# First model's up-projection: two pairs of slots over the scaled residual, ahead of the norm

### What is the reference?

```python
x = x + merged @ w_out[l]
h = rms_norm(x, norm_ffn[l])            # x * rsqrt(mean(x*x) + 1e-6) * norm_ffn[l]
ff_g, ff_u = jnp.split(h @ ffn_up[l], 2, axis=-1)
ff_g = causal_dwconv(ff_g, ffn_conv_w[l], ffn_conv_b[l])
x = x + (jax.nn.gelu(ff_g) * ff_u) @ ffn_down[l]
...
mod = silu(c) @ ada_w_2[l] + ada_b_2[l]     # 1024 -> 6144, of the second model
```

### What was edited?

The scaled residual x·gain is rounded and split as soon as x is complete, tile by tile in the order of the output banks. Pairs 0 and 1 of the up-projection run over it; 1/rms, spread over all partitions and copied to an SBUF tile (`root_wide`), is multiplied into their outputs as VectorE takes them from the banks. Meanwhile normalised tiles are made, and their halves replace the scaled ones in place, each when pair 1 has used it; pairs 2 to 11 run over these. The sums for the norm and the spread stand inside the second slot of pair 0. `turn_over` and `norm` are no longer called here. The loads and sums 0 and 1 of the modulation move ahead of the last two slots of the output projection: both loads are issued by ScalarE once all eight merged tiles are complete, and VectorE's first sum waits for both. `fold` moves into the down-projection's first slot, whose first product per bank now goes in the order 0, 1, 2, 3, 6, 7, 4, 5.

```diff
 def pe_feature(...):  + order=range(KD), ready=None
+                    if ready is not None and b == 0:
+                        pe.wait_ge(ready, KD + at + 1)
...
+    def pe_first_plain(self, pe, u, n, order, sums, spread):
+        for s in (0, 1):
+            pe.wait_ge(ring.split[s], u + 1)
+            for at, k in enumerate(order):
+                if s == 0:
+                    pe.wait_ge(n.hi, at + 1)
+                for t in (0, 1):
+                    if at == 0:
+                        pe.wait_ge(n.x, order.index(b) + 1)
...              # two products with hi, then (s == 0) wait for n.lo, one with lo, for t = 0, 1
+                if s == 1 and at == 0:
+                    sums(pe)
+                if s == 1 and at == 2:
+                    spread(pe)
+    def pe_second_plain(self, pe, u, order, spent):
...              # as pe_feature; slot 1 goes k by k through both banks, and
+                elif s == 1 and t == 1:
+                    last.then_inc(spent, 1)
...
+    def plain(self, gain, conditions):
+        def sums(pe):
+            pe.wait_ge(n.pair, 7)
+            k.sum_slot(pe, n, 0, True, True).then_inc(n.summed, 1)
+        def act_part(act):
+            conditions.first_loads(act)
+            self.act(act)
+            k.schedule.hi(act, last_u, 0)
+            for i, m in enumerate(self.order):
+                act.wait_ge(n.x, i + 1)
+                if i == KD - 2:
+                    act.wait_ge(k.ring.done[1], last_u)
+                k.nc.scalar.activation(k.hi[:, i, :], k.x[:, m, :], ACT.Copy, scale=gain(m)).then_inc(n.hi, 1)
+                if i == KD - 2:
+                    k.schedule.hi(act, last_u, 1)
+                k.square_act(act, n, i, m)
+            k.schedule.hi(act, last_u + 1, 0)
+            k.root_act(act, n)
+            act.wait_ge(n.spread, 1)
+            k.nc.scalar.activation(root_wide, k.ps[:, 6, :], ACT.Copy).then_inc(root_ok, 1)
+        def dve_part(dve):
...              # lo_of(i): waits n.hi, one scalar_tensor_tensor x * gain - hi
+            conditions.add(dve, 0)
+            self.slot_dve(dve, 1, 0)
+            conditions.add(dve, 1)
+            self.slot_dve(dve, 1, 1)
+            for i in range(KD):
+                self.add_dve(dve, i)
+                if i == 0:
+                    k.schedule.lo(dve, last_u, 0)
+                else:
+                    lo_of(i - 1)
+                if i in (3, 5):
+                    k.six_dve(dve, n, i // 2 - 1)
+            lo_of(KD - 1)
+            k.schedule.lo(dve, last_u, 1)
+            k.six_dve(dve, n, 2)
+            k.six_dve(dve, n, 3)
+            self.free_banks(dve)
+            k.rstd_dve(dve, n)
+            k.schedule.lo(dve, last_u + 1, 0)
...
+    def conditions(self, ada):
+        def first_loads(act):
+            act.wait_ge(merged, KD)
+            for i in (0, 1):
+                load(act, i)
+        def add(dve, i):
+            dve.wait_ge(ada_in, 32 if isinstance(i, int) and i == 0 else i * 16 + 16)
...              # the sum as before: one product, seven multiply-adds, transpose, reduce
...
+            self.pe_first_plain(pe, u, n, order, add_up, spread)
+            self.pe_second_plain(pe, u + 1, order, spent)
+            self.pe_feature(pe, u + 2, order=order, ready=n.lo)
+            with pe.Fori(3, LAST) as i:
+                self.pe_feature(pe, i + u, order=order)
-            fold().then_inc(mod_ps, 1)
...              # ScalarE, ahead of its loop, which now begins at pair 2
+            gelu(act, 0)
+            self.schedule.hi(act, u + 2, 0)
+            for at in range(KD):
+                act.wait_ge(n.normed, at + 1)
+                if at < KD - 1:
+                    act.wait_ge(spent, at + 1)
+                else:
+                    act.wait_ge(ring.done[1], u + 2)
+                nc.scalar.activation(self.hi[:, at, :], normed[at], ACT.Copy).then_inc(n.hi, 1)
+            self.schedule.hi(act, u + 2, 1)
+            gelu(act, 1)
...              # VectorE, ahead of its loop, which now begins at pair 2
+            dve.wait_ge(root_ok, 1)
+            rooted_pads(0)
+            conv(0)
+            rooted_values(0)
+            self.schedule.lo(dve, u + 1, 1)
+            gated(0)
+            normalised()
+            rooted_pads(1)
+            self.schedule.lo(dve, u + 2, 0)
+            lower(0, 4)
+            conv(1)
+            lower(4, KD)
+            rooted_values(1)
+            self.schedule.lo(dve, u + 2, 1)
+            gated(1)
...              # bank_ready of the down-projection
+            elif m == 6:
+                fold(pe)
+        down.bank_ready, down.first_order = bank_ready, (0, 1, 2, 3, 6, 7, 4, 5)
```

More of the change, by code:

```diff
@@ L127 @@
 MergeParts = namedtuple("MergeParts", "pe act dve bank_ready first_done")
+PlainParts = namedtuple("PlainParts", "n gain order sums spread root_wide root_ok")
+Conditions = namedtuple("Conditions", "first_loads load add sums")
 NormSems = namedtuple("NormSems", "x squared pair summed mean root rstd spread normed hi lo")
@@ L355, in param, with pe_feature @@
         return self.cols[:, buf, row:row + n]
-    def pe_feature(self, pe, u, spent=None, between=None, done=0):
+    def pe_feature(self, pe, u, spent=None, between=None, done=0, order=range(KD), ready=None):
         ring, hi, lo = self.ring, self.hi, self.lo
@@ new lines, in pe_second_plain @@
+    def pe_second_plain(self, pe, u, order, spent):
+        ring, hi, lo = self.ring, self.hi, self.lo
+        for s in (0, 1):
+            wh = ring.hi[:, s].rearrange("p (k n) -> p k n", k=8)
+            wl = ring.lo[:, s].rearrange("p (k n) -> p k n", k=8)
+            steps = [(at, t) for at in range(KD) for t in (0, 1)]
+            if s == 0:
+                steps.sort(key=lambda step: step[1])
+            pe.wait_ge(ring.split[s], u + 1)
+            for at, t in steps:
+                b, k, cols = 2 * s + t, order[at], slice(t * P, t * P + P)
+                if at == 0:
+                    pe.wait_ge(ring.bank_free[b], u)
+                last = three_pass(self.nc, self.ps[:, b, :], (wh[:, k, cols], wl[:, k, cols]),
+                                  (hi[:, at, :], lo[:, at, :]), at == 0, at == KD - 1)
+                if at == KD - 1:
+                    last.then_inc(ring.done[s] if t else ring.tile[s], 1)
+                elif s == 1 and t == 1:
+                    last.then_inc(spent, 1)
@@ L743, in slot_pe @@
             op = self.base + 2 * s + kk
-            for m in range(KD):
+            for m in (self.first_order if first and kk == 0 else range(KD)):
                 if first and kk == 0:
@@ L2038, in ffn_up @@
+    def ffn_up(self, late, conditions, mod_at, params, down):
+        n, gain, order, add_up, spread, root_wide, root_ok = late
+        sums, condition = conditions.sums, conditions.add
+        ada_used, mod_ps, mod_ok, mod_sums = (self.core.sem("ada_used"), self.core.sem("mod_ps"),
+                                              self.core.sem("mod_ok"), self.core.sem("mod_sums"))
+        normed = [self.arena[:, a, :] for a in (8, 9, 10, 11, 12, 13, 15, 18)]
         nc, core, ring, ps, A = self.nc, self.core, self.ring, self.ps, self.arena
@@ L2051, in between @@
                 params.pe(pe)
[L2053 to L2062, removed]
@@ new lines, in pe_part, with fold @@
+            self.pe_feature(pe, u + LAST, spent, between, order=order)
+        def fold(pe):
+            pe.wait_ge(mod_sums, 1)
+            columns = sums.rearrange("p (c r) -> p r c", r=4)
+            for r in range(4):
+                for half in (0, 1):
+                    last = nc.tensor.matmul(ps[32 * r:32 * r + 32, 4, 0:48],
+                                            self.c("ident2")[:, 32 * half:32 * half + 32], columns[:, r, :],
+                                            start=(half == 0), stop=(half == 1))
+            last.then_inc(mod_ps, 1)
@@ L2079, in turn @@
                 self.schedule.hi(act, i + (u + 1), 0)
[L2080 to L2083, removed]
+                gelu(act, i)
+            with act.Fori(2, LAST) as i:
                 turn(i)
@@ L2108, in conv @@
                     ins.then_inc(conv_ok, 1)
[L2110 to L2122, removed]
-                                               turned.rearrange("p (b q) -> p b q", q=32), AX.X, ALU.add)
             def product(i, t):
```

124 lines of the change are left out of this document (94 added, 30 removed).

### Where does the old version spend its time?

The page is one execution under the profiler, slowest core; times in us unless marked ns, Lnnn a source line. Parts: engine busy times, 40 slices in busy tenths (PEclk is TensorE's granted clock), DMA queues, the critical chain, the costliest instruction groups (busy, mean ns, idle before and its releaser), DMA issues. The chain is left out here.

```text
span 3591.6 us, 53181 instructions
## 1 busy us (share of the span) xinstructions
PE 3524.8 (98%) x21547; PEld 2899.6 (81%) x21547; DVE 2133.1 (59%) x2993; ACT 1397.9 (39%) x1599; POOL 0.2 (0%) x4
## 2 busy tenths in 40 slices
PE   8999999999999999999999999999999999999998
PEld 6778888887877788888878878988888778888887
DVE  6888465876368884558763657653233667652233
ACT  6455433343255544333432434233222443332223
POOL 0000000000000000000000000000000000000000
PEclk9999999999999999999999999999999999999999
DMA  4222223554232222226542331132222330122322
GB/s 130 80 78 64 81 84 105 201 187 163 85 87 84 72 70 75 90 98 207 187 164 82 96 129 49 49 108 93 95 94 85 104 128 27 61 106 96 102 94 70
DMA packets 273303, 364.38 MB, mean 101 GB/s; under 512 B 22636, under 2 KB 218976, under 8 KB 271840
## 3 DMA queue, kind: packets, MB, share of 16 engines
q1 hardware_dynamic: 247856, 311.34, 26.9%
q10 hardware_dynamic: 25264, 50.43, 4.0%
HBM read 351.79 MB, written 9.96 MB: 101 GB/s over the span
## 5 line engine op out<-in xcount | busy, mean ns | idle before, releaser
L249 PE MATMUL banks<-act_hi,w_hi 128*128 128x512 f32 x4064 | 1607.4, 396 | 23.5 <-issue 6.3
L251 PE MATMUL banks<-act_hi,w_lo 128*128 128x512 f32 x4064 | 1584.3, 390 | 0.0
L250 PE MATMUL banks<-act_lo,w_hi 128*128 128x512 f32 x4064 | 1582.8, 389 | 0.0
L171 DVE TENSOR_TENSOR w_lo<-w_raw,w_hi 128x2048 fp32r<-128x2048 f32 (+1 forms) x280 | 629.2, 2247 | 636.2 <-ACT w_hi L165 632.1
L249 PEld LDWEIGHTS banks<-act_hi,w_hi 128*128 128x128 f32 x4064 | 762.8, 188 | 220.0 <-issue 46.8
L251 PEld LDWEIGHTS banks<-act_hi,w_lo 128*128 128x128 f32 x4064 | 762.2, 188 | 162.3
L250 PEld LDWEIGHTS banks<-act_lo,w_hi 128*128 128x128 f32 x4064 | 762.9, 188 | 157.6 <-issue 3.8
L165 ACT ACTIVATE w_hi<-w_raw 128x2048 fp32r<-128x2048 f32 (+1 forms) x280 | 526.6, 1881 | 910.0 <-PE banks L251 846.6
L2115 DVE SCALAR_TENSOR_TENSOR arena<-arena,small 128x512 f32<-128x512 f32 x168 | 126.3, 752 | 12.9
L249 PE MATMUL banks<-w_hi,act_hi 128*128 128x256 f32 x384 | 111.0, 289 | 3.6 <-DVE w_lo L171 3.6
L250 PE MATMUL banks<-w_lo,act_hi 128*128 128x256 f32 x384 | 109.3, 285 | 0.0
(11 more groups left out here) (387 smaller groups left out, 3428.4 us busy)
## 6 DMA issues: line engine op xcount, KB each, us to landing
w_raw<-in_w_in SPq DMA_DIRECT2D x98, 1024.0 KB, 5.4
w_raw<-in_ffn_up SPq DMA_DIRECT2D x48, 1024.0 KB, 5.3
arena<-in_ada_w ACTq DMA_DIRECT2D x24, 2048.0 KB, 8.1
w_raw<-in_w_gu SPq DMA_DIRECT2D x44, 1024.0 KB, 5.1
w_raw<-in_ffn_down SPq DMA_DIRECT2D x24, 1024.0 KB, 4.9
w_raw<-in_w_down SPq DMA_DIRECT2D x20, 1024.0 KB, 4.9
w_raw<-in_w_out SPq DMA_DIRECT2D x16, 1024.0 KB, 4.9
w_raw<-in_w_branch SPq DMA_DIRECT2D x12, 1024.0 KB, 5.1
```

What stands on the lines that cost most here:

```text
L171: self.core.nc.vector.tensor_tensor(view(self.lo[:, s]), view(self.raw[:, s]), view(self.hi[:, s]).bitcast(FP32), ALU.subtract)\
L249: nc.tensor.matmul(out, wh, ah, start=first, stop=False)
L250: nc.tensor.matmul(out, wh, al, start=False, stop=False)
L251: return nc.tensor.matmul(out, wl, ah, start=False, stop=last)
```

### How fast was the old version?

| | |
|---|---|
| median of three runs | 3593.36 us (3591.95 to 3596.92) |
| span of the profiled execution | 3591.6 us; the median of the runs is 1.8 us more, the fastest run 0.4 us |
| TensorE busy | 3524.8 us, 98% |
| VectorE busy | 2133.1 us, 59% |
| ScalarE busy | 1397.9 us, 39% |
| mean granted TensorE clock | 0.993 of 2.4 GHz |

### Faster or slower?

About level: a run takes 0.19% more time than it did.

The changed kernel takes 3599.99 us, median of 16 runs (3596.52 to 3603.04); the kernel before took 3593.16 in runs beside it (16, 3591.11 to 3596.92). The ratio is 1.0019, with a 95% interval of 1.0013 to 1.0026: 0.19% slower, which is clear of the noise and stays under the 0.2% that the prediction calls no change. The forecast was 3596.5, range 3585 to 3603. The profiled execution spans 3596.3 us against 3591.6.

A forecast was written before the change was run, and what follows sets the result against it. TensorE, busy 98% of the span, was taken as the bound, so only breaks in its stream pay; 18.2 us added less 15.1 saved gives +3.1 on 3591.6, plus 1.8 from span to median: 3596.5 us, range 3585 to 3603.

The forecast's parts named there:

- Its first step: Norm before the up-projection: first pairs run ahead of it, 2.7 us left per layer, 15.1 us saved together (13.9 to 16.3).
- Its second step: Ahead of output slot (1,0): VectorE's wait for both loads makes TensorE pause 7.0 us per layer (4.0 to 7.9).
- the landing: Both early loads, issued at 557.2, reach the semaphore at 573.0 (570.0 to 573.9), their body at 0.40 MB per us.
- The Trainium skill's fit: Early loads: 2.0 us plus bytes at 436 GB/s lands 5.24 MB at 571.2, as an estimate; pause 5.2 us.
- The clock: Behind the pause: products at half pace after TensorE's idling lose 1.5 us per layer (0.4 to 3.4).
- The fold's 0.6 us: First down-projection slot: folding the modulation sums inside TensorE's stream costs 0.6 us per layer (0.3 to 1.0).
- The second sum: Before output slot (1,1): nearly hidden, its operand half ready at 595.7 while slot (1,0) ends no earlier than 595.3.
- the third pair: Up-projection: no wait for normalised tiles, margin 1 to 1.5 us; its rival, 2 us per layer, 3600.5 us, chance 0.12.
- at nothing: Costed zero: k order, copies and halves of normalised tiles, two fewer loop sums, SP's parameter loads; down-projection wait stays.
- The bounds of all terms: Whole kernel: low and high ends of all terms were said to give 3583 to 3606 us.
- the loads land in time: Faster rival, output slot (1,0): loads land by 566.0, no pause, only gain and fold remain; -13.9 us, 3579, chance 0.12.
- The slower rival: Behind each pause the clock stays at 1.2 GHz for 6.8 us and loads land last; +8.7 us, 3602, chance 0.18.

The follow-up runs named there:

- experiment 1: Changed kernel, but the first early modulation sum waits for its own load alone, not for both loads; 3580.78 us.
- experiment 2: As experiment 1, but the two early loads are issued in the other order, so the first sum's load is second in the queue; 3598.33 us.
- experiment 6: Changed kernel with 36 zero-block products filling TensorE's pause between output slots (0,1) and (1,0); 3595.57 us.
- experiment 5: Changed kernel with 27 zero-block products filling TensorE's pause between output slots (0,1) and (1,0); 3598.49 us.
- experiment 3: Changed kernel with both early sums behind VectorE's halves for output slots (1,0) and (1,1) instead of ahead of them; 3584.98 us.
- experiments 1 to 9: Nine edited kernels; not named singly are the changed kernel without early sums and loads (3580.83 us) and experiment 1 with the fold back (3580.29 us).
- experiment 9: Changed kernel with one early load, its sum between the slots' halves, the second load and sum in the up-projection, and the fold back; 3579.94 us.
- experiment 7: Changed kernel with the fold back behind the last up-projection product and the down slot's banks in their old order; 3596.49 us.
- experiment 10: As experiment 9, with ten identity products behind the fold filling TensorE's idle time at the end of the up-projection; 3576.76 us.

### Why was the prediction right?

Its first step, that the gain at the norm is real, is shown: the stage fell by 16.9 us (forecast 15.1), because sums and spread cost 1.8 us per layer in place of the 2.7 taken from rows of before. The row of the spread, 1.65 us from 1592.62, was taken while the clock fell, as a window of the kernel before shows (granted clock 0.56); here the clock stays at 1.00 and the spread takes 1.05.
```profile
1593.00:1594.00 1.00, 1.00 (x8) 1.00 (x7) 0.00 (x0) 1.00 (x1) 0.00 (x0) 0.56 0.00 0
```

Its second step, that the count of 32 holds TensorE ahead of slot (1,0), is shown by experiments 1 and 2. The pause was put at 7.0 us (4.0 to 7.9) and measured 8.4, above its bounds, and 7.2. The term that was off is the landing: the loads were issued at 554.7 and came 17.2 and 16.0 us later, where the forecast had 15.8. Its rate was right for the body; what it lacked is the end, as windows of the changed kernel show (last column GB/s):
```profile
566.00:569.00 3.00, 3.00 (x15) 2.49 (x14) 0.00 (x0) 0.95 (x2) 0.00 (x0) 1.00 1.04 388
569.00:570.00 1.00, 1.00 (x6) 0.81 (x6) 0.00 (x0) 0.00 (x0) 0.00 (x0) 1.00 0.77 285
570.00:571.00 1.00, 1.00 (x6) 0.84 (x5) 0.00 (x0) 0.00 (x0) 0.00 (x0) 1.00 0.09 35
571.00:572.00 1.00, 1.00 (x7) 0.81 (x6) 0.10 (x1) 0.00 (x0) 0.00 (x0) 1.00 0.03 10
```
The last 45 KB take two us, at a DMA share of 0.09 and 0.03 of the 16 engines. How long this end is varies: in the second layer the loads landed 16.0 us behind the issue in the changed kernel, 16.9 in experiment 6 and 17.2 in experiment 5. Why isn't shown. The Trainium skill's fit, weighed in the prediction from "DMA: Bandwidth & Descriptors", section "Anatomy of one DMA — SWDGE (gpsimd) path", gave as an estimate an earlier landing still, 571.2 in the frame of before or 568.8 here against 571.9; it is for another issue path and for one transfer, and the measurement decides. By the section "Rules for kernel authors" of that page of the Trainium skill, a wait belongs late; experiment 3, which does that, agrees by 15 us.

The clock was put at 1.5 us per layer and is 10.4 - 8.4 = 2.0 and 9.8 - 7.2 = 2.6; experiment 6 shows that this is the clock's, since with work in the pause the clock stays up and the slots end late by little more than the pause. The fold's 0.6 us is 0.56 in the trace. The second sum was hidden and the third pair didn't wait, as forecast: TensorE comes to it 56.23 - 10.88 = 45.4 us behind the seam, where 46.2 were counted.

What the prediction had at nothing and wasn't: half clock at the end of the first layer's up-projection, 1.7 us. The kernel before had such a stretch in its second layer alone. In the first layer TensorE idles 3.20 us there, before 2.93 behind the fold's 0.56: the fold, moved away, no longer stands in this wait. In the profiled executions of the two kernels and of experiments 1 to 9, the idle time at this place was 3.10 to 5.31 us seventeen times, and half clock followed each time; it was 2.67 to 2.93 us five times, and half clock followed once, in experiment 7 (2.70). So the fold's move is the likely cause, which no experiment shows by itself. Experiment 10 shows that filling the gap keeps the clock up. The length of the idle time isn't all: the 2.1 us of experiment 5 were followed by half clock too, and the 2.7 us of experiment 3, in the first layer, weren't. What decides is open.

**The sum.** In the forecast -15.1 + 14.0 + 3.0 + 1.2 make +3.1; measured are -16.9 at the norm, 15.6 for the pauses, 4.6 for the clock behind them, 1.1 for the fold and 1.7 for the clock at the end of the first up-projection, together +6.1, against 6.8 by the medians. The mechanism is the one forecast. That a gain too small by 1.8 us covered part of costs too small by 4.8 is luck. The bounds of all terms, given as 3583 to 3606, do not come out of them: -6.9 and +10.7 on 3593.4 are 3586.5 and 3604.

The rivals: "the loads land in time" had nearly the right price, 3579 against 3580.8 in experiment 1, in part by luck: that kernel gains more at the norm than the rival had and still has pauses that it put at nothing. Its condition isn't quite met even there: with a landing at 564.8 TensorE pauses 1.3 us, and 563.6 (566.0 in the frame of before) was the latest that would not hold it. What I did not ask is whether the first load alone would meet it. The slower rival's long stretch at half clock did come, 6.8 us by the windows from 579 to 587, yet some 3 us of it lay inside the pause, so it cost 2.0 and not 3.4.

### What carries over to other kernels?

Where work is moved ahead to fill an idle engine, look at what it waits for: one wait in an in-order queue holds all that stands behind it, and here a count for two transfers instead of one cost 19 us, which turned a gain of 13 us into a loss of 7. Give each transfer its own count, issue the one needed first first, and put the work behind the critical instructions of its engine, with an eye on what it pushes back there (experiments 3 and 9). Price a pause of TensorE with the clock behind it, and fill a pause that can't be removed.

### What did the runs show of the hardware?

Two loads issued back to back on one queue (at 554.7 in experiment 1, 554.5 in experiment 2) are served one after the other: the first lands 10.2 us later (experiment 1), the second 17.3 (experiment 2). Beside a load of weights on another queue they share the packets evenly, not the bytes: in 562 to 565 of the changed kernel both queues moved 201 packets, and the weights, in larger ones, 0.81 MB against 0.39.
```profile
q1 hardware_dynamic: 201, 0.81, 68.6%
q10 hardware_dynamic: 201, 0.39, 33.7%
```
Small products hold the granted clock as well as large ones: 64x64 by 128 columns of zeros kept it at 1.00 for 8 us (experiment 6), while the same products with 2.1 us of idle time behind them did not (experiment 5).
